# Eight-core hybrid decoder trunk: key and value weights issued earlier, one key load moved to another queue, value stores issued by ScalarE

**Trace summary.** How to read it: one execution, slowest core, us unless ns; L and a number is a source line. 1 busy time by engine, 2 the same in 40 slices (tenths; PEclk the granted TensorE clock), 3 DMA queues, 4 the chain that set the end, 5 groups by cost and what they waited for, 6 DMA issues and landing times.

```text
span 3156.0 us, 55373 instructions; the slowest of 8 cores (3126.3 to 3156.0 us)
## 1 busy us (share of the span) xinstructions
PE 2860.3 (91%) x19524; PEld 1603.5 (51%) x19524; DVE 1360.6 (43%) x2405; ACT 1178.1 (37%) x1905; POOL 498.4 (16%) x663
## 2 busy tenths in 40 slices
PE   2999999799969999998789999998788788999997
PEld 1444666344434446664334456644566654444664
DVE  0123424566553235235412252377576556224426
ACT  1221321656554214215432143131478855322313
POOL 0011110011121101103531011045420011000000
PEclk9999999899989999999999999999899998999998
DMA  7767777355448978948679559463458842434661
GB/s 133 136 107 134 129 119 120 41 82 79 85 87 119 145 114 130 142 71 169 189 146 133 86 100 136 79 129 99 117 141 200 188 138 61 80 68 81 127 114 55
DMA packets 216618, 363.45 MB, mean 115 GB/s; under 512 B 83536, under 2 KB 140272, under 8 KB 216224
## 3 DMA queue, kind: packets, MB, share of 16 engines
q0 software_dynamic: 89472, 243.14, 49.5%
q1 hardware_dynamic: 117856, 105.83, 12.1%
q10 hardware_dynamic: 9024, 10.95, 1.2%
HBM read 545.44 MB, written 65.78 MB: 194 GB/s over the span
## 4 chain that ended last, share of the span: by engine, by line
PE 73%; DMA 9%; issue 5%; ACT 5%; DVE 4%; SPq 2%; POOL 1%; DVEq 0%; ACTq 0%; POOLq 0%
PE psF L967 19%; PE psF L972 18%; PE psF L999 15%; PE psF L2491 3%; PE psF L1021 2%; DMA k_fm<-k_out 2%; PE psF L1594 2%; DMA f_wup<-w_up 2%; PE psF L1522 1%; DMA x<-xin 1%; PE psF L3092 1%; DMA f_wdn<-w_dn 1%; PE psF L1413 1%; DMA qscr<-q_st 1%; PE psF L2829 1%
## 5 line engine op out<-in xcount | busy, mean ns | idle before, releaser
L967 PE MATMUL psF<-f_h,f_wup 128*128 128x512 bf16 (+2 forms) x3520 | 698.5, 341 | 32.3 <-DMA f_wup<-w_up 15.0
L972 PE MATMUL psF<-f_h,f_wup 128*128 128x512 bf16 (+2 forms) x3520 | 691.4, 340 | 2.8 <-DVE f_g L1182 2.8
L1182 DVE TENSOR_TENSOR f_g<-psF,f_sa 128x512 bf16<-128x512 f32 (+2 forms) x440 | 258.9, 589 | 904.1 <-PE psF L972 862.8
L999 PE MATMUL psF<-f_g,f_wdn 128*128 128x512 bf16 (+2 forms) x2992 | 541.8, 343 | 11.4 <-DVE f_g L1182 7.7
L1116 ACT ACTIVATE f_sa<-psF 128x512 f32<-128x512 f32 (+2 forms) x440 | 226.3, 515 | 835.4 <-PE psF L967 826.3
L967 PEld LDWEIGHTS psF<-f_h,f_wup 128*128 128x128 bf16 x3520 | 340.2, 98 | 307.2 <-issue 51.7
L972 PEld LDWEIGHTS psF<-f_h,f_wup 128*128 128x128 bf16 x3520 | 345.7, 98 | 277.5 <-issue 10.3
L999 PEld LDWEIGHTS psF<-f_g,f_wdn 128*128 128x128 bf16 x2992 | 290.6, 98 | 255.9 <-issue 16.5
L680 DVE SCALAR_TENSOR_TENSOR x<-psF,mods,x 128x512 f32<-128x512 f32 (+2 forms) x160 | 103.1, 644 | 381.7 <-PE psF L999 348.2
L656 ACT ACTIVATE f_zq<-x 128x512 f32<-128x512 f32 (+2 forms) x140 | 76.9, 549 | 448.9 <-DVE x L680 375.6
L887 POOL DMA_DIRECT2D f_wup<-w_up x176 | 94.2, 536 | 801.8 <-PE psF L972 739.0
(11 more groups left out here) (310 smaller groups left out, 3357.3 us busy)
## 6 DMA issues: line engine op xcount, KB each, us to landing
f_wup<-w_up POOLq DMA_DIRECT2D x176, 512.0 KB, 8.6
f_wdn<-w_dn POOLq DMA_DIRECT2D x64, 704.0 KB, 8.4
ada_w<-w_ada POOLq DMA_DIRECT2D x64, 512.0 KB, 7.1
qscr<-q_st SPq DMA_DIRECT2D x96, 128.0 KB
x<-xin SPq DMA_DIRECT2D x4, 2048.0 KB
g_w<-w_in_v POOLq DMA_DIRECT2D x8, 1024.0 KB, 10.6
g_w<-w_in_r POOLq DMA_DIRECT2D x8, 1024.0 KB, 10.1
g_w<-w_outa POOLq DMA_DIRECT2D x8, 1024.0 KB, 10.3
```

The source lines that it names most:

```text
L967: m = e.matmul(pa, lhsT=wt[:, 0, k, :], rhs=f_h[:, k, lo - h0:lo - h0 + n], start=(k == 0), stop=(k == KC - 1))
L972: m = e.matmul(pu, lhsT=wt[:, 1, k, :], rhs=f_h[:, k, lo - h0:lo - h0 + n], start=(k == 0), stop=(k == KC - 1))
L999: m = e.matmul(Y, lhsT=f_wdn[w % 2][:, kk, :], rhs=f_g[:, kk, lo - h0:lo - h0 + n], start=(kk == 0), stop=(kk == NJ - 1))
L1182: e.tensor_tensor(out=f_g[:, j, lo - h0:lo - h0 + n], in0=bank(2 + u % 2, n), in1=f_sa[u % 2][:, 0:n], op=ALU.mult).then_inc(v_g, 1)
```

**Starting point.**

| measured | value |
| --- | --- |
| time, median of 3 runs | 3140.66 us (3139.86 to 3140.88) |
| the profiled execution, its own time | 3157.86 us |
| span of its slowest core (core 5) | 3156.0 us; the cores span 3126.3 to 3156.0 |
| busy share of that span | PE 91%, DVE 43%, ACT 37%, POOL 16% |
| chain that ended last | PE 73%, DMA 9%, issue 5%, ACT 5%, DVE 4% |
| K and V stage, 1443 to 1597 us | PE busy 125.1 of 154 us |
| around the start of attention, 2190 to 2245 us | PE busy 43.0 of 55 us, mean granted clock 0.89 |
| SyncE issues of k_fm<-k_out | x32, 332/1784/10276 ns min/median/max, 12.5 us median to landing |
| GpSimd issues of vscr<-k_vst | x34, 517/700/751 ns, 10.1 us median to landing |

**Reference program.**

```python
def trunk(x, c, positions, gla_states, k_past, v_past, p):
    for l in range(2):
        if l == 1:
            kv_shift, kv_scale = split(silu_c @ w_ada_kv + b_ada_kv)
            k_rows, v_rows = split(modulate(x, kv_shift, kv_scale) @ w_kv)   # (T, 1024) each
            k_rows = rope(k_rows, positions)          # outputs in float32
        x = post_norm(x, 0.5 * swiglu(modulate(x, ...), w_ffn1_up, w_ffn1_down), ...)   # 1024 -> 2*2816 -> 1024
        y = gla_mixer(...) if l == 0 else dilated_mixer(...)
        x = post_norm(x, y, ...)
        x = post_norm(x, 0.5 * swiglu(modulate(x, ...), w_ffn2_up, w_ffn2_down), ...)

def dilated_mixer(h, positions, k_ctx, v_ctx, w_q, w_out, is_prompt):
    q = rope(h @ w_q)                 # 3 groups x 16 heads x 64
    for g in range(3):                # dilation 1, 4, 16
        o, lse = dilated_group(q[g], k_ctx, v_ctx)    # 129 keys for each query
    return merge(outs, lses) @ w_out
```

**Patch.** Three things are moved; no arithmetic is changed.

1. The first halves of the key and value weights, k_wk[0] and k_wv[0], were issued after the last down weights of the second FFN. They are now issued right behind the down weights of blocks c = 2 and c = 4 of its second half.
2. The load of the second head pair's keys was the last thing that ScalarE issued before its own attention work, behind a wait for the last query stores. SyncE now does that wait and load at the start of its attention program, behind its first two query loads.
3. The bf16 value stores to vscr were issued by GpSimd right behind its cast. ScalarE now issues them one round later, and the last four at the end of the stage.

```diff
--- before.py
+++ after.py
@@ -926,6 +926,8 @@
                     pool_ada_w(e, ADA_DN.get((f, c)))
                 if f == 0 and hi == 1:
                     pool_gla_early(e, c)
+                elif f == 1 and hi == 1:
+                    pool_kv_early(e, c)
 
     def pool_ffn_enter(e, f, j):
 
@@ -2154,13 +2156,14 @@
         dve_gla_sres(e)
         dve_ln_stats(e, GLA_LI, T, 16)
 
-    def pool_kv_early(e):
-        e.wait_ge(p_upu, UP[1, 1, NJ - 1, 1718] + 1)
-        e.dma_start(out=k_wk[0], in_=w_kv_d[:, :, 0:512]).then_inc(d_wk[0], 16)
-        e.dma_start(out=k_wv[0], in_=w_kv_d[:, :, 1024:1536]).then_inc(d_wv[0], 16)
+    def pool_kv_early(e, c):
+        if c == 2:
+            e.wait_ge(p_upu, UP[1, 1, NJ - 1, 1718] + 1)
+            e.dma_start(out=k_wk[0], in_=w_kv_d[:, :, 0:512]).then_inc(d_wk[0], 16)
+        elif c == 4:
+            e.dma_start(out=k_wv[0], in_=w_kv_d[:, :, 1024:1536]).then_inc(d_wv[0], 16)
 
     def pool_kv(e):
-        pool_kv_early(e)
         e.wait_ge(p_y, RES[2, DN_END, KC - 1] + 1)
         e.dma_start(out=k_wk[1], in_=w_kv_d[:, :, 512:1024]).then_inc(d_wk[1], 16)
         e.dma_start(out=k_wv[1], in_=w_kv_d[:, :, 1536:2048]).then_inc(d_wv[1], 16)
@@ -2199,6 +2202,8 @@
         vi_ = k_vo[vi % 4][0:nt]
         vo = k_vst[vi % 4][0:nt]
         e.tensor_copy(out=mk(vo, [vo.ap[0], (192, 4), (128, 2), (1, 64)]), in_=mk(vi_, [vi_.ap[0], (128, 4), (64, 2), (1, 64)])).then_inc(g_vb, 1)
+
+    def act_kv_vscr(e, vi):
         lo, nt, hb = KV_V[vi]
         e.wait_ge(g_vb, vi + 1)
         vs = k_vst[vi % 4][0:nt]
@@ -2324,6 +2329,8 @@
             for n, vi in enumerate(KV_R[r]):
                 act_kv_vo(e, vi)
                 if n < 2:
+                    if r > 0:
+                        act_kv_vscr(e, 2 * r - 2 + n)
                     act_kv_kb(e, 2 * r + n)
             if r == KUT:
                 e.wait_ge(g_ko, 2 * KUT + 2)
@@ -2339,6 +2346,8 @@
                 for lo_, k_ in mod_q[:2]:
                     act_mod1(e, f_h0[:, :, lo_:lo_ + 512], lo_, 512, k_, mods[:, 1], 0, 8, 2)
                 mod_q = mod_q[2:]
+        for vi in range(30, 34):
+            act_kv_vscr(e, vi)
 
     def act_kv_vo(e, vi):
         lo, nt, hb = KV_V[vi]
@@ -2722,6 +2731,9 @@
         for b in range(2):
             e.wait_ge(p_s, b + 1)
             dma_qload16(e, 2, b, d_qz[2 + b])
+        for s, n in qst_sem[4:]:
+            e.wait_ge(s, n + 16 * 12)
+        dma_kload(e, 1)
         for st in range(NSTEP):
             pi = st // 4
             e.wait_ge(p_s, set_no(st, 2 if st < 62 else 1) + 1)
@@ -2879,9 +2891,6 @@
             dma_qload(e, st)
             if st < 2:
                 dma_qload16(e, 1, st, d_qz[st])
-        for s, n in qst_sem[4:]:
-            e.wait_ge(s, n + 16 * 12)
-        dma_kload(e, 1)
 
     def act_att(e):
         act_att_first(e)
```

**After the run.** The edit cost 0.76% of the run time.

| measured | before | changed |
| --- | --- | --- |
| time, median (lowest to highest) | 3140.77 us (3139.86 to 3147.78), 4 runs | 3166.55 us (3159.26 to 3172.84), 4 runs |
| ratio | | 1.0076, interval 1.0048 to 1.0105 |
| span of the eight cores in the profiled execution | 3126.3 to 3156.0 us | 3145.4 to 3157.7 us |

In some executions of most of these kernels the cores of one die or of both get a lower granted clock and take over 1% longer; these are left out of all times here. The change made the kernel slower by about 24 us. The two profiled executions hide most of that on their slowest cores (3156.0 and 3157.7 us), since the one of before was a long one for its kernel (3157.86 us against a median of 3140.77) and the one after a short one. So both traces are compared core by core.

A forecast was written before the change was run, and what follows sets the result against it. TensorE was taken to bound nearly all of the kernel, standing still at two places the change touches. 5 us from early weights plus 10 us at attention, value stores zero, made 15 us less: 3125.7 us, between 3112 and 3136.

The forecast's parts named there:

- The value stores were counted as zero: K and V stage: 34 issues of about 0.34 us added to ScalarE, GpSimd freed; net zero, error some 6 us either side.
- The way to the other side: Value stores fill ScalarE's DMA queue, issues near 1.8 us, value copies delayed; time near 3150 us; chance of slower 0.06.
- The wait for the value weights: K and V stage: TensorE's 8.72 us wait for k_wv plus slow matmuls, 11.4 us; 7 last, less 2 us: 5 us.
- The down product ahead: Before the K and V stage: early weight loads delay down weights of blocks 3 and 5, costing 2 us in all.
- The key load was worth 10 us: Start of attention: TensorE's 9.80 us standstill; ScalarE can begin some 9 us earlier; 10 us won with the small terms.
- the 1 us that SyncE's loads might give back: Start of attention: SyncE's loads for the next steps begin little earlier than before, and may give back 1 us.
- the 2 us for TensorE's clock: Start of attention: TensorE's clock is no longer lost to the gap, worth about 2 us by the K and V rows.
- The stage is held by its stores: Later K and V stage: GpSimd waits 33.1 us for key stores; so about two thirds of the early start lasts.

**Why the prediction was wrong.**

The forecast was 3125.7 us, 15 us less than before; the kernel took 3166.55 us where it had taken 3140.77, 1.0076 times the time of before (1.0048 to 1.0105).

**The main cause: the bf16 value stores, moved to ScalarE's queue and a round later.** With these stores put back alone the kernel took 0.998 of the time before (0.9964 to 0.9996). From the first key product to the first down product of the next FFN, the cores took 312.6 us before, 332.4 in the changed kernel and 309.2 with the stores put back. The loss has two parts, worked out from the same stretch:

| who issues | in the round of the cast | a round later |
| --- | --- | --- |
| GpSimd | 309.2 us | 322.3 us |
| ScalarE | 343.9 us | 332.4 us (the change) |

With GpSimd, the round of delay costs 13.1 us, nearly all behind the last value product, where VectorE waits for the staging buffers to be free. ScalarE's queue costs 34.7 us in the same round and 10.1 us a round later, so the two do not add. In the same round ScalarE spent 98 us of the stage on issuing its two kinds of value store (median core), a round later 44, and before the change 13.

**Why that queue is slower for these stores.** A store writes its 128 rows through a destination with an outer dimension of 4. With a destination of one dimension of 128, which puts the rows where attention does not look for them and so serves for the time alone, the same stretch took 283.2 us from ScalarE in place of 343.9, and 282.4 us from GpSimd in place of 309.2, both issued in the round of the cast. With the same scattered rows written as four stores of 32 rows it took 316.3 us from ScalarE in place of 343.9, and SyncE's key stores landed in 4.1 us in place of 14.4. So the outer dimension of 4 slows not only the store itself but the other queues' stores too. The semaphores show how: such a store from ScalarE raises its own once after about 1 us and then four times, the last after 14.2 us in the median, where the stores of 32 rows raise it 16 times; and of the 16 parts of a key store 12 had landed after 4.2 us in the changed kernel, while the 13th took 6.9 and the last 12.2 (before, the 12th took 6.8, the 13th 7.5). The mean rate of all DMA from 1440 to 1600 us was 189 GB/s before, 177 in the changed kernel and 212 with the dimension of 128.

That ScalarE's queue merely carries too much was excluded: with the bf16 stores on it and the float32 value stores moved to GpSimd's, it moved 5.36 MB in that window, less than the 7.98 MB before the change, and the stretch still took 335.5 us.

The Trainium skill (DMA: Bandwidth & Descriptors, Why a DMA increments its semaphore by 16 and not by 1) states that a DMA uses the largest number of engines up to 16 that divides the slowest dimension of both sides, here 4; the four late raises of the semaphore, against 16 for the stores of 32 rows, agree with it. The same section says that a DMA issued by SyncE or ScalarE takes the lowest-numbered of the engines, and one issued by GpSimd a run of consecutive ones that moves on from store to store. That would explain why four parts of every other store were late beside ScalarE's stores, where before the lateness was spread over all 16, and why the form of the destination cost 60.7 us on ScalarE's queue and 26.8 on GpSimd's. The traces count the parts but do not name the engines, and GpSimd's stores raise their semaphore 16 times in either form, so this stays argued.

Step by step:

- *The value stores were counted as zero, with an error of 6 us.* This is the step that failed. The sum priced an issue (0.34 us) and not a landing. In the changed kernel the 34 issues took 24 to 46 us of ScalarE, by core, where 34 x 0.34 us is 12; and the sum had no term at all for the landing: the stores landed 14.2 us after their issue in the median and up to 21, where the median was 10.2 us before. There are four staging buffers for two stores a round of some 9 us; a store that waits a round and then lands in 14 us holds its buffer longer than the two rounds that there are. GpSimd's casts waited 82.5 us in all on the slowest core, 0.2 us before, and the stretch took 20 us more.
- *The way to the other side was ScalarE blocked by issues of 1.8 us, and 3150 us.* The direction was right and the mechanism only in part. An issue took 0.53 us in the median on five cores and 0.8 to 1.15 on three, and TensorE's waits for value copies, 16 to 23 us by core before, came to 22 to 35 us; but the first to wait was GpSimd, at its casts, and TensorE then stood 12 to 16 us behind the last stores, where it had been 2.5 to 7 before. ScalarE was the one that held up the rest where it issued in the round of the cast (on the slowest core 1.1 us in the median for a bf16 store and 1.5 for a float32 one, and 97.1 us of casts waiting for its copies).
- *The wait for the value weights was worth 11.4 us, of which 5 would remain net.* It was read from the slowest core, where the first value product came 12.3 us behind the first key product. The median core had 5.2 us, and no core of any kernel here had less than 3.5. With the stores put back, the weights early and the key load moved, the stretch took 309.2 us, and with the key load alone 312.1: 2.9 us won. The down product ahead took 85.4 us in place of 81.8: 3.6 us lost, not 2. The early weights were worth nothing that these runs can tell from zero.
- *The key load was worth 10 us.* This held. Alone it took the kernel to 0.9957 of the time before (0.9936 to 0.9979), and the gap between the first and the next scores went from 10.9 to 1.5 us on the median core. Two small terms of the sum did not show and cancelled: the 1 us that SyncE's loads might give back and the 2 us for TensorE's clock. From the next scores to the end the cores took 912.4 us with it and 912.2 before.
- *The stage is held by its stores.* This was seen, and not followed up. GpSimd's 33.1 us of waiting for key stores was the sign that landing times ruled here, and a change to how stores are issued should have been priced by landings.

**What to carry to other kernels.**

Price a moved store by how long its buffer stays taken, from the write into it to the landing, against the rounds that the buffers last, and look at who reuses that memory at the end of the stage; the issue time is the small part. Before moving a DMA to another queue, read its access pattern: here stores with an outer dimension of 4 on the device-memory side cost time on both queues that were tried, most on ScalarE's, and four stores of 32 partitions each freed the other queues as well, at the price of more issues. Count the issues too: with 136 of them ScalarE became what TensorE waited for. Take a wait that is to be removed from all eight cores, since the slowest core of one execution shows it at its largest.

**What the runs showed of the hardware.**

That a store with an outer dimension of 4 slows stores which do not have it: with the value stores in four parts the float32 value stores landed in 2.8 us, with one dimension of 128 in 6.5, and with the outer dimension of 4 in 14.7 us (all issued by ScalarE; the first of these kernels spreads its stores over a longer stage than the second, and a shorter one than the third). Their semaphores show where the time goes: a quarter of each such store is late, four parts of 16. The form of the destination costs much even with GpSimd's queue as in the kernel before: neighbouring rows in one dimension took 26.8 us from the stretch, more than all that the change aimed at. On GpSimd's queue the outer dimension of 4 also goes with more and smaller packets. In the window from 1440 to 1600 us the kernel with the stores put back had 6779 packets under 512 B, with one dimension of 128 it had 2912, and with the scattered stores issued by ScalarE 1121. Two more stores in this kernel, kscr and qscr, also have an outer dimension of 4 on the device-memory side and are issued by SyncE. Those to kscr raise their semaphore five times as well, and landed 14.4 us after the issue in the median in the kernel before, 14.9 in the changed one and 3.9 with the value stores in four parts; another form for them was not tried.
